# A hybrid transformer layer on eight cores: a written-out step order with GDN and S5 ahead of all attention, and feed-forward weights in 0.5 MB transfers, two at a time

## The chip, the cores and the metric

The kernel runs on all 8 cores of one Trainium2 chip. Each core has its own TensorE (PE, with its weight loads shown as PEld), VectorE (DVE), ScalarE (ACT), GpSimdE (POOL) and a SyncE (SP) that issues the transfers; each computes 64 of the 512 output rows and exchanges nothing with the others. The metric is the device time of one execution, in microseconds, of the slowest core.

## The reference

One layer over x of 512 tokens by 1024, in float32. A normalised x is projected by one matrix to the inputs of four mixers. Their outputs (4 x 256 columns) go through `w_out`, the residual is added, and a gated feed-forward net with a causal convolution follows:

```python
proj = rmsnorm(x, norm1_g) @ w_in
o_a = gated_deltanet(a_q, a_k, a_v, a_z, a_a, a_b, ...)   # 4 heads of 64, chunks of 64 tokens, a 64x64 triangular solve per chunk
o_b = moba_attention(m_q, m_k, m_v)                       # 4 heads of 64; at 512 tokens plain causal attention
o_c = mla_attention(c_q, c_kv, c_kr, ...)                 # 4 heads, 64 + 32 rotated columns
o_d = s5_ssm(s_u, ...)                                    # diagonal complex recurrence, gelu, gated linear unit
x = x + concatenate([o_a, o_b, o_c, o_d]) @ w_out
gate, val = split(causal_dwconv(rmsnorm(x, norm2_g) @ ffn_w_up, ffn_conv_w))   # d_ff 2816, 3 taps
return rmsnorm(x + (silu(gate) * val) @ ffn_w_down, final_norm_g)
```

## The kernel before

Every core receives a frame of 512 tokens that ends with its own 64 (zeros ahead of the first tokens), runs the recurrences over the whole frame, and attention, `w_out` and the feed-forward net for its last 66 tokens alone (64 and a halo of 2). All matrices are float32; a matmul of the trace appears as two instructions, each with a weight load.

**One list sets the order of all engines.** `ORDER` (L518 to L565) is a list of steps, and each engine runs through it in turn and issues what it has to do in that step. A step that waits holds up everything behind it on its engine. `proj` and `evac` steps fill a PSUM bank with a projection (`k0`, `uA`, `mk0`, `zm`, ...) and empty it; projections use two banks in turn, so each waits until the one two before it is emptied. The steps of the gated delta net (GDN) are, for each of two pairs of heads, `gkk`, `gkq`, `gv`, then six levels of a blocked triangular inverse (`m1`, `m2`), `yt`, `guw`, `gpt`, seven chunk steps `rec`, and `gws`, `gfin`, `gout`, `gfac`, `gouT`. The S5 steps are `z`, `horner`, `bu`, `scan`, `y`, `gelu`, `glu`. An attention head u (0 to 3 moba, 4 to 7 mla) takes `score`, `diag`, `pt`, `pv`. `out` k multiplies one 128-row piece of the mixed outputs by `w_out` and accumulates all eight pieces in two banks. `woven` mixes the two GDN chains with the list `FILL` and the attention steps by the rates in `PACE`; some attention steps and six of the eight `out` steps therefore come between GDN steps, and the last `out` steps come after them.

**Weights** lie in units of 2 MB (128 partitions x 16 KB). Units 0 to 5 hold the projections, 6 and 7 `w_out`, units 8 to 24 (`U_FFN0` on) the feed-forward net in the order of `FFN_ORDER`: up0 up1 up2 up3 down0 up4 up5 down1 up6 up7 down2 up8 up9 down3 up10 down4 down5, the last one half full. Units 0 to 7 take turns in the three slots of `ring`. The 17 feed-forward units take turns in nine slots (`FFN_SLOTS`): the S5 tables (`rot` and `s5w`), the S5 buffer, the ring slot of unit 5, three slots in the GDN buffers, the frame `hT`, and the two other ring slots. SP issues the units in order (L613 to L632), one 2 MB transfer for each (two of 1 MB in the S5 tables), and waits before each until what lay in its slot has been used (`slot_free`): the S5 `y` product for the first two, both pairs' last GDN step for all three GDN slots, the last `pv` for `hT`, the `out` products for the ring. No limit is set on the number of transfers under way. Ahead of unit 8 SP also waits for the rotated MLA key (`krot`) and loads the 66 rows of x for the residual into `utok`.

**Feed-forward.** `up_group` (L1000) is 64 matmuls of 128 x 64 by 66 columns, `down_part` (L1022) 8 of 64 x 512 for a full unit. PE waits for a unit's landing ahead of its first matmul. VectorE and ScalarE do the convolution and the gate; the two PSUM banks for `up` are used in turn.

**The rotated MLA key** is formed by three VectorE operations of 32 x 512 at the end of the `mlaq` step (L1460 to L1462), and GpSimdE copies it to the other three heads (L1799). In the S5 `scan` step VectorE runs two scans and four products, and GpSimdE adds them to two sums (L1793, L1794) when all four are done.

Of the kernel before, what the change touches and what calls it, by code (L numbers as in the profile page):

```python
# [18 lines left out]
ALU = mybir.AluOpType  # L19
# [4 lines left out]
RING = 3  # L24
# [37 lines left out]
MIX_ORDER = [6, 7, 2, 3, 4, 5, 0, 1]  # L62
# [41 lines left out]
WARM = 3  # L104
WUQ, WUKV, WGLU = 2 * D, 3 * D, 3 * D + 512
# [120 lines left out]
def hybrid_core(nc, a):  # L226

    ctx = ExitStack()
    with ctx:
# [131 lines left out]
        gain = rstd  # L361
        y_sb = gkv[:].rearrange("p j t -> p (j t)")[:, JF * OWN:JF * OWN + L]
# [5 lines left out]
        FFN_SLOTS = [S_S5, S_S5BUF, U_LATE % RING, S_GDN, S_GDN + 1, S_GDN + 2, S_FRAME, U_OUT0 % RING,  # L368
# [4 lines left out]
        def bank(b, n=L, at=0):  # L373
# [13 lines left out]
        slot_loaded = [sem(f"weights_loaded{s}") for s in range(RING + 6)]  # L387
        first_loaded = [sem(f"first_tile_loaded{m}") for m in range(3)]
# [29 lines left out]
         magz_ready) = (sem(n) for n in (  # L418
# [3 lines left out]
            "glu_gate", "s5_mixed", "scan_decay"))  # L422
# [75 lines left out]
        def steps(plan):  # L498

            out = []  # L500
            for name in plan:
                out += [(name.split()[0], int(name.split()[1]))] if " " in name else tile(name)
            return out

        def chain(p):
            levels = [(s, (p, l)) for l in range(1, LEVELS) for s in ("m1", "m2")]
            return ([("gkk", p), ("gkq", p), ("gv", p), ("m1", (p, 0))] + levels + [("yt", p), ("guw", p), ("gpt", p)]
                    + [("rec", (p, c)) for c in range(NCH - 1)] + [("gws", p), ("gfin", p), ("gout", p), ("gfac", p), ("gouT", p)])

        def woven(main, fill):  # L510

            out, n = [], 0
# [27 lines left out]
        for u in range(2 * H):  # L540
            fill += [("pt", u)]
            if u:
                fill += [("pv", u - 1)]
# [1282 lines left out]
```

## Time and profile before

| | us |
|---|---|
| median of 3 runs | 341.06 (337.29 to 345.22) |
| the profiled execution, its time | 339.2 |
| its span on the slowest core (core 6) | 337.4 |
| spans of the eight cores | 328.8 to 337.4 |
| PE busy on core 6 | 293.2 (87%) |

The span runs from the first to the last instruction of a core; the execution's time lies 1.8 us above it. In the rows further down, each digit of an engine's line is the busy share of one fortieth of the span (8.4 us) in tenths. A row of the instruction view gives start, duration, engine and line, what is written from what, the number of instructions merged, and in brackets the idle time before and what ended it; "issue" there means that the profile shows nothing that the engine waited for.

### The profile page before, as it was taken

To read this page: it belongs to the slowest core of one execution; us is meant where nothing else is said; L and a number is where in the kernel's file an instruction comes from. 1 tells how busy PE (TensorE), PEld (TensorE's weight loads), DVE (VectorE), ACT (ScalarE), POOL (GpSimd) and SP (SyncE) were. 2 spreads that over 40 slices of the span, in tenths; PEclk is the share of its full clock that TensorE was granted. 3 is DMA by queue.
4 is the path that set the end of the run, shared out by engine and by line. 5 is a ranking of instruction groups with operands and counts; after the bars stand their busy time and mean duration, and the time that the engine had idled before them with its cause. 6 is when DMAs were issued, how large, how long until landed. Compare 5 with 4: busy or idle time off the path is not lost.

```text
span 337.4 us, 8972 instructions; the slowest of 8 cores (328.8 to 337.4 us)
## 1 busy us (share of the span) xinstructions
PE 293.2 (87%) x3988; PEld 212.9 (63%) x3988; DVE 140.3 (42%) x354; ACT 111.7 (33%) x243; POOL 56.5 (17%) x120
## 2 busy tenths in 40 slices
PE   5899999989989999999999299999895577969693
PEld 2344644667778865768996274776885557747470
DVE  1788659613542126532316914434223322334231
ACT  2524943843420301223436328324131201121113
POOL 9310293197010000000705320000000000000000
PEclk9599999999979999999999969599997979999799
DMA  6999352250000015001607007950699999999931
GB/s 118 324 347 317 131 193 57 68 183 2 0 2 2 2 68 183 2 2 33 219 2 253 0 0 229 323 231 3 223 313 327 334 319 328 355 355 340 355 163 31
DMA packets 6405, 56.85 MB, mean 168 GB/s; under 512 B 864, under 2 KB 864, under 8 KB 2912
## 3 DMA queue, kind: packets, MB, share of 16 engines
q1 hardware_dynamic: 6368, 56.30, 51.0%
q8 instruction: 31, 0.51, 0.6%
q14 instruction: 6, 0.05, 0.1%
HBM read 56.03 MB, written 0.26 MB: 167 GB/s over the span
## 4 chain that ended last, share of the span: by engine, by line
PE 75%; DVE 8%; issue 7%; ACT 5%; DMA 2%; POOL 1%; SPq 0%; DVEq 0%; ACTq 0%; POOLq 0%
PE ps L643 71%; PE ps L748 3%; DMA hT<-frame 2%; DVE q L1457 1%; DVE arena L1508 1%; DVE arena L1605 1%; DVE arena L1602 1%; ACT L1056 1%; DVE magz L1661 0%; PE ps L714 0%; DVE gkv L1340 0%; DVE arena L1595 0%; DVE arena L1503 0%; POOL arena L1780 0%; POOL arena L1786 0%
## 5 line engine op out<-in xcount | busy, mean ns | idle before, releaser
L643 PE MATMUL ps<-hT,ring 128*64 128x66 f32 (+2 forms) x432 | 74.2, 350 | 3.1 <-DMA ring<-weights 2.2
L643 PEld LDWEIGHTS ps<-hT,ring 128*64 128x64 f32 (+1 forms) x432 | 35.6, 154 | 32.8 <-issue 25.6
L643 PEld LDWEIGHTS ps<-arena 128*64 128x64 f32 (+1 forms) x828 | 35.2, 146 | 18.2 <-issue 11.0
L643 PE MATMUL ps<-arena 128*64 128x64 f32 (+1 forms) x828 | 40.3, 235 | 6.6 <-DVE gkv L1547 6.6
L643 PE MATMUL ps<-ring,hT 128*128 128x256 f32 x128 | 30.4, 386 | 0.0
L1310 ACT ACTIVATE magz<-const,vec 128x64 f32<-128x64 f32 x44 | 11.7, 336 | 49.2 <-DVE const L1655 49.2
L1528 DVE TENSOR_TENSOR arena<-ps,const 128x512 f32<-128x512 f32 x12 | 8.3, 692 | 44.5 <-PE ps L643 44.5
L643 PEld LDWEIGHTS ps<-ring,hT 128*128 128x128 f32 x128 | 23.6, 190 | 5.0 <-issue 1.7
L643 PE MATMUL ps<-mok,arena 128*64 128x66 f32 x640 | 21.5, 226 | 5.7 <-issue 5.6
L1063 ACT ACTIVATE arena<-ps 64x512 f32<-64x512 f32 x24 | 14.1, 589 | 34.6 <-PE ps L748 34.3
L643 PEld LDWEIGHTS ps<-mok,arena 128*64 128x64 f32 x640 | 21.0, 141 | 6.8 <-issue 6.5
L1655 DVE TENSOR_TENSOR const<-ps,gate 128x264 f32<-128x264 f32 x11 | 4.8, 432 | 47.3 <-PE ps L643 40.6
L1661 DVE SCALAR_TENSOR_TENSOR magz<-const,vec,magz 128x64 f32<-128x64 f32 x88 | 18.2, 280 | 13.3 <-ACT magz L1310 13.3
L643 PE MATMUL ps<-mok,ring 128*64 128x66 f32 x384 | 13.8, 237 | 4.1 <-issue 4.1
L643 PEld LDWEIGHTS ps<-mok,ring 128*64 128x64 f32 x384 | 13.7, 152 | 5.2 <-issue 5.2
L748 PE MATMUL ps<-const,arena 128*64 128x128 f32 x96 | 13.4, 286 | 0.9 <-DVE arena L1537 0.6
L748 PEld LDWEIGHTS ps<-const,arena 128*64 128x64 f32 x96 | 10.7, 116 | 4.1 <-issue 2.7
L643 PE MATMUL ps<-arena,gkv 128*64 128x512 f32 x48 | 13.2, 683 | 0.0
L1757 POOL MEMSET arena<- 128x528 f32 x1 | 0.5, 537 | 63.6 <-ACT su L1140 63.6
L1537 DVE TENSOR_TENSOR arena<-arena,ps 128x512 f32<-128x512 f32 x10 | 6.9, 686 | 9.9 <-PE ps L643 9.9
L1277 ACT ACTIVATE hT<-ps,smx 66x512 f32<-66x512 f32 x8 | 5.5, 683 | 15.6 <-DVE smx L1628 15.6
L1627 DVE TENSOR_REDUCE smx<-ps 66x1 f32<-66x512 f32 x8 | 5.5, 686 | 12.1 <-PE ps L643 12.1
(292 smaller groups left out, 440.6 us busy)
## 6 DMA issues: line engine op xcount, KB each, us to landing
ring<-weights SPq DMA_DIRECT2D x11, 2048.0 KB, 21.0
arena<-weights SPq DMA_DIRECT2D x8, 2048.0 KB, 28.3
hT<-weights SPq DMA_DIRECT2D x2, 2048.0 KB, 32.1
hT<-frame SPq DMA_DIRECT2D x8, 256.0 KB, 8.2
ring<-weights SPq DMA_DIRECT2D x4, 512.0 KB, 9.8
rot<-weights SPq DMA_DIRECT2D x2, 1024.0 KB, 22.9
s5w<-weights SPq DMA_DIRECT2D x2, 1024.0 KB, 26.0
const<-constants SPq DMA_DIRECT2D x1, 1610.0 KB, 15.0
```

The costliest lines, as they stand in the source:

```text
L643: return pe.matmul(out, lhsT, rhs, start=start, stop=stop)
L748: ins = pe.transpose(YT[:, c, :], s["X"][:, c], ident)
L1056: act.preload_act_table_set("natural_log_exp_and_others")
L1063: act.activation(half(blocks_of[p]["Y"], e)[:, :, e, :], YT[:, :, CH * e:CH * e + CH], ACT.Copy).then_inc(invT_ready[p], 1)
L1277: act.activation(prob[u % PROBS], bank(6 + u % 2)[0:WIN], ACT.Exp, bias=smx[:, 1, u:u + 1], scale=SCALE[m], accum_out=smx[:, 2, u:u + 1]). ...
L1310: act.activation(conv[g % 2][:, m], up_sb[g % 2][:, m, HALO:WIN], ACT.Copy, scale=V("taps", 2 * 2 * JF + tile_of(g, m))).then_inc(up_tap, 1)
L1457: ins = dve.tensor_tensor(q96[HD:MLA_QK, h], r1[32 * h:32 * h + 32], r2[32 * h:32 * h + 32], ALU.add)
L1528: dve.tensor_tensor(s["M1"], ps3(4 + p), mask, ALU.mult).then_inc(m1_ready[p], 1)
L1537: dve.tensor_tensor(s["X"], s["X"], ps3(4 + p), ALU.subtract).then_inc(x_ready[p], 1)
L1627: link(dve.reduce_max(smx[:, 0, u:u + 1], bank(6 + u % 2)[0:WIN], axis=AX.X))
L1655: dve.tensor_tensor(up_sb[g % 2], up, rstd_row.unsqueeze(1).broadcast_to([P, 4, WIN]), ALU.mult).then_inc(up_scaled, 1)
L1661: dve.scalar_tensor_tensor(t, up_sb[g % 2][:, m, tap:tap + OWN], V("taps", 2 * JF * tap + m // 2 * JF + 2 * g + m % 2), t, ALU.mult, ALU.a ...
```

## The change

The rates and the fill list give way to a text, `WEAVE`, in which all steps from the first inverse level on stand in their order; the projection `uA:4` there means four of its eight parts. In it the GDN and S5 steps and the projections come first, and the attention steps from the end of the second GDN pair on; the pieces of `w_out` are numbered so that GDN and S5 pieces come first. The rotated MLA key becomes a step of its own (`krope`, in place in `misc`), early on, and the copies to all four heads another (`kcopy`). The S5 `scan` step is divided in three. Of the GDN slots, the first waits for the first pair alone; `hT` and a ring slot change places in the order of slots. A feed-forward unit is transferred as four parts of 0.5 MB, counted in turn by two semaphores of its slot, and SP waits ahead of each part for the landing of the part two before it (`AHEAD = 2`). PE waits for both semaphores of a unit. Ahead of unit 8 SP waits for the end of `mlaq` in place of `krot`.

```diff
@@ -59,16 +59,22 @@
-MIX_ORDER = [6, 7, 2, 3, 4, 5, 0, 1]
-FILL = ["bt", "lt0", "lt1", "lt2", "lt3", "uA", "uB", "z 0", "mk0", "z 1", "mk1", "su", "cq", "horner 0", "bu 0",
-        "css", "zm", "bu 1", "kvss", "cqn 0", "scan 0", "mlaq", "mlak0", "mlak1", "y 0", "gelu 0",
-        "mlavA", "mlavB", "glu 0", "glu 1", "score 0", "score 1", "diag 0", "score 2", "diag 1"]
-LEAD = 0
-PACE = (0.0, 0.114, 0.339, 0.424, 0.552, 0.625, 0.714, 0.803, 1.0)
+MIX_ORDER = [0, 1, 6, 7, 2, 3, 4, 5]
+WEAVE = """
+m1.0.1 bt gkk.1 lt0 m2.0.1 lt1 uA:4 gkq.1 uA m1.0.2 lt2 gv.1 lt3 krope.0 uB:2 m2.0.2 uB:2 m1.1.0 uB:2
+m1.0.3 uB:2 m1.1.1 z.0 su m2.0.3 m2.1.1 z.1 mk0:2 m1.0.4 horner.0 m1.1.2 mk0:2 m2.0.4 mk0:1 m2.1.2 mk0:2
+m1.0.5 mk0:1 m1.1.3 cq m2.0.5 css m2.1.3 bu.0 yt.0 kvss m1.1.4 bu.1 zm:1 guw.0 zm:1 m2.1.4 zm:1 gpt.0 zm m1.1.5 scan.0 rec.0.0 mk1:2
+m2.1.5 scan.1 rec.0.1 mk1:1 yt.1 scan.2 mk1:1 rec.0.2 mk1:1 cqn.0 guw.1 rec.0.3 mk1:1 rec.0.4 mk1:2 rec.0.5 mlaq gpt.1 y.0 rec.0.6 gelu.0 mlak0 rec.1.0
+mlak1 rec.1.1 kcopy.0 glu.0 glu.1 mlavA gws.0 rec.1.2 mlavB gfin.0 rec.1.3 gout.0 score.0 rec.1.4 gfac.0
+score.1 rec.1.5 gouT.0 score.2 diag.0 rec.1.6 out.2 gws.1 out.3 gfin.1 gout.1 gfac.1
+pt.0 diag.1 score.3 out.0 pt.1 pv.0 gouT.1 diag.2 score.4 out.1 pt.2 pv.1 diag.3 score.5
+pt.3 pv.2 diag.4 score.6 out.4 pt.4 pv.3 diag.5 score.7 out.5
+pt.5 pv.4 diag.6 pt.6 pv.5 diag.7 pt.7 pv.6 out.6 pv.7 out.7
+"""
@@ -102,6 +108,8 @@
+PART = D
+AHEAD = 2
@@ -359,13 +367,14 @@
...
+        swapped = mix[0:32].rearrange("p k t -> p (k t)")[:, 0:L]
-        FFN_SLOTS = [S_S5, S_S5BUF, U_LATE % RING, S_GDN, S_GDN + 1, S_GDN + 2, S_FRAME, U_OUT0 % RING,
+        FFN_SLOTS = [S_S5, S_S5BUF, U_LATE % RING, S_GDN, S_GDN + 1, S_GDN + 2, U_OUT0 % RING, S_FRAME,
@@ -385,6 +394,7 @@
...
+        slot_odd = [sem(f"odd_parts_loaded{s}") for s in range(RING + 6)]
@@ -477,10 +487,15 @@
+        transfers = [(1, 0) if u < U_FFN0 else (2, 2) if u < UNITS - 1 else (1, 1) for u in range(UNITS)]
         def loaded(u):
-            return slot_loaded[slot_of[u]], 16 * len(slots[slot_of[u]]) * turn[u]
+            return slot_loaded[slot_of[u]], 16 * sum(transfers[v][0] for v in range(u + 1) if slot_of[v] == slot_of[u])
+        def odd_loaded(u):
+            return slot_odd[slot_of[u]], 16 * sum(transfers[v][1] for v in range(u + 1) if slot_of[v] == slot_of[u])
@@ -495,69 +510,38 @@
...
+        def planned(text):
+            steps, parts = [], {}
+            for word in text.split():
+                name, _, n = word.partition(":")
+                step, *args = name.split(".")
+                if args:
+                    args = tuple(int(x) for x in args)
+                    steps.append((step, args[0] if len(args) == 1 else args))
+                    continue
+                first, whole = parts.get(name, 0), PARTS.get(name, 1)
+                parts[name] = min(first + int(n or whole), whole)
+                steps += [("proj", (name, i)) for i in range(first, parts[name])]
+                if parts[name] == whole:
+                    steps.append(("evac", name))
+            return steps
+        ORDER += [("gkk", 0)] + tile("ckv")[5:] + [("silu", "k1"), ("silu", "v1")] + tile("mvA")[:3] + [("gkq", 0)]
+        ORDER += tile("mvA")[3:] + [("gv", 0), ("s5pow", 0), ("gnorm", 1)] + tile("mvB")[:3] + [("m1", (0, 0))] + tile("mvB")[3:5]
+        ORDER += planned(WEAVE)
+        UNIT_FREE = {0: [done("k1")], 1: [done("ckv")], 2: [done("uB")], 3: [done("mk1")], 4: [done("zm")],
@@ -569,7 +553,7 @@
             first = {S_FRAME: [(pv_done, 2 * H)], S_S5: [(y_ps, 1)], S_S5BUF: [(y_ps, 1)]}
-            first.update({S_GDN + n: [(late_dve[p], MIXED) for p in range(PAIRS)] for n in range(3)})
+            first.update({S_GDN + n: [(late_dve[p], MIXED) for p in range(1 if n == 0 else PAIRS)] for n in range(3)})
@@ -610,21 +594,26 @@
+            sent = []
             for u in range(1, UNITS):
                 for s, n in slot_free(u):
                     sp.wait_ge(s, n)
                 if u == U_FFN0:
-                    sp.wait_ge(krot, 1)
+                    sp.wait_ge(*used("mlaq"))
                     sp.dma_start(x2T.rearrange("p k t -> p (k t)"), a["window"]).then_inc(s_win, 16)
-                pieces = slots[slot_of[u]]
-                n = UNIT // len(pieces)
-                for i, piece in enumerate(pieces):
-                    m = n if u < UNITS - 1 else min(n, D * (JF - DPU * (DOWNS - 1)) - n * i)
-                    if m > 0:
-                        sp.dma_start(piece[:, 0:m], a["weights"][u][:, n * i:n * i + m]).then_inc(loaded(u)[0], 16)
+                if u < U_FFN0:
+                    sp.dma_start(slot(u), a["weights"][u]).then_inc(loaded(u)[0], 16)
+                    continue
+                parts = sum(transfers[u])
+                for n in range(parts):
+                    landed, whole = odd_loaded(u) if n % 2 else loaded(u)
+                    if len(sent) >= AHEAD:
+                        sp.wait_ge(*sent[-AHEAD])
+                    sp.dma_start(weights_at(u, PART * n, PART), a["weights"][u][:, PART * n:PART * n + PART]).then_inc(landed, 16)
+                    sent.append((landed, whole - 16 * ((parts - 1 - n) // 2)))
@@ -954,8 +943,7 @@
                     if u == H:
                         pe.wait_ge(*used("mlak1"))
                         pe.wait_ge(*used("mlaq"))
-                        pe.wait_ge(krot, 1)
-                        pe.wait_ge(kcopy, H - 1)
+                        pe.wait_ge(kcopy, H)
@@ -999,6 +987,7 @@
             def up_group(g, u):
                 pe.wait_ge(*loaded(u))
+                pe.wait_ge(*odd_loaded(u))
@@ -1456,10 +1446,11 @@
                             ins = dve.tensor_tensor(q96[HD:MLA_QK, h], r1[32 * h:32 * h + 32], r2[32 * h:32 * h + 32], ALU.add)
                         ins.then_inc(free, 1)
-                        dve.wait_ge(*used(name))
-                        dve.tensor_tensor(ropet[0:32, 0], misc[0:32], C("ropec", hi=32), ALU.mult)
-                        link(dve.tensor_tensor(ropet[0:32, 1], misc[32:64], C("ropes", lo=32, hi=64), ALU.mult))
-                        dve.tensor_tensor(k96[HD:MLA_QK, 0], ropet[0:32, 0], ropet[0:32, 1], ALU.add).then_inc(krot, 1)
+                elif step == "krope":
+                    dve.tensor_tensor(swapped, misc[32:64], C("ropes", lo=32, hi=64), ALU.mult)
+                    link(dve.tensor_tensor(misc[0:32], misc[0:32], C("ropec", hi=32), ALU.mult))
+                    dve.tensor_tensor(misc[0:32], misc[0:32], swapped, ALU.add).then_inc(krot, 1)
@@ -1595,15 +1586,18 @@
                 elif step == "scan":
-                    dve.wait_ge(rot_sum, 1)
-                    dve.wait_ge(magz_ready, 1)
-                    mz = magz[:].rearrange("p s t -> p (s t)")
-                    for r in range(2):
-                        ins = dve.tensor_tensor_scan(rotated[:, r], mz, rotated[:, r], 0.0, ALU.mult, ALU.add)
-                    link(ins)
-                    for m, (r, t) in enumerate(((0, rotc), (1, rots), (0, rots), (1, rotc))):
-                        ins = dve.tensor_tensor(prod[:, m], rot4[:, r], t[:, :, 0:WIN], ALU.mult)
-                    ins.then_inc(unrot, 1)
+                    if arg == 0:
+                        dve.wait_ge(rot_sum, 1)
+                        dve.wait_ge(magz_ready, 1)
+                        mz = magz[:].rearrange("p s t -> p (s t)")
+                        for r in range(2):
+                            dve.tensor_tensor_scan(rotated[:, r], mz, rotated[:, r], 0.0, ALU.mult,
+                                                   ALU.add).then_inc(scanned, 1)
+                    else:
+                        dve.wait_ge(scanned, 2)
+                        both = ((0, 0, rotc), (1, 1, rots)) if arg == 1 else ((2, 0, rots), (3, 1, rotc))
+                        for m, r, t in both:
+                            dve.tensor_tensor(prod[:, m], rot4[:, r], t[:, :, 0:WIN], ALU.mult).then_inc(unrot, 1)
@@ -1789,16 +1783,18 @@
                 elif step == "scan":
-                    pool.wait_ge(unrot, 1)
-                    pool.tensor_tensor(prod[:, 0], prod[:, 0], prod[:, 1], ALU.add).then_inc(xs_ready, 1)
-                    pool.tensor_tensor(prod[:, 2], prod[:, 2], prod[:, 3], ALU.subtract).then_inc(xs_ready, 1)
-                elif step == "evac" and arg == "mlaq":
-                    pool.wait_ge(xs_ready, 2)
+                    if arg:
+                        pool.wait_ge(unrot, 2 * arg)
+                        m, op = ((0, ALU.add), (2, ALU.subtract))[arg - 1]
+                        pool.tensor_tensor(prod[:, m], prod[:, m], prod[:, m + 1], op).then_inc(xs_ready, 1)
+                        pool.wait_ge(xs_ready, arg)
+                elif step == "kcopy":
                     pool.wait_ge(krot, 1)
-                    for h in range(1, H):
-                        copy(k96[HD:MLA_QK, h], k96[HD:MLA_QK, 0]).then_inc(kcopy, 1)
-                        pool.wait_ge(kcopy, h)
+                    pool.wait_ge(*done("mlaq"))
+                    for h in range(H):
+                        copy(k96[HD:MLA_QK, h], misc[0:32]).then_inc(kcopy, 1)
+                        pool.wait_ge(kcopy, h + 1)
```

## Rows read from the trace of the kernel before

**Rows 1.** The page: GB/s in 40 slices.
```profile
GB/s 118 324 347 317 131 193 57 68 183 2 0 2 2 2 68 183 2 2 33 219 2 253 0 0 229 323 231 3 223 313 327 334 319 328 355 355 340 355 163 31
```

**Rows 2.** By stages: length, busy (count) of PE, PEld, DVE, ACT, POOL; clock; DMA; GB/s.
```profile
187.90:200.00 12.10, 5.54 (x25) 4.40 (x26) 6.59 (x13) 2.96 (x5) 4.39 (x5) 0.72 0.00 0
...
242.30:331.70 89.40, 69.97 (x1528) 58.15 (x1528) 26.12 (x111) 18.38 (x61) 0.00 (x0) 0.94 0.91 310
331.70:337.40 5.70, 0.28 (x4) 0.20 (x4) 0.75 (x1) 1.10 (x4) 0.00 (x0) 0.93 0.20 46
237.00:324.80 87.80, 67.64 (x1611) 59.04 (x1607) 25.24 (x104) 16.46 (x55) 0.00 (x0) 0.94 0.96 328
```

**Rows 3.** PE's instructions in the feed-forward stage.
```profile
246.27 2.00 PE L643 MATMUL ps<-mov,ones 128*128 128x66 f32 x16
...
256.86 5.38 PE L643 MATMUL ps<-mok,ring 128*64 128x66 f32 x121 [4.12 <-issue]
...
291.03 3.92 PE L643 MATMUL ps<-mok,ring 128*64 128x66 f32 x127
...
315.01 2.76 PE L643 MATMUL ps<-mok,arena 128*64 128x66 f32 x62 [3.71 <-issue]
...
325.76 3.60 PE L643 MATMUL ps<-hT,gkv 128*64 128x512 f32 x15
329.68 1.90 PE L643 MATMUL ps<-ring,gkv 128*64 128x512 f32 x7 [0.32 <-DVE gkv L1666]
```

**Rows 4.** The page: PE's instructions, and the queue of instruction packets (count, MB, share).
```profile
PE 293.2 (87%) x3988; PEld 212.9 (63%) x3988; DVE 140.3 (42%) x354; ACT 111.7 (33%) x243; POOL 56.5 (17%) x120
...
q8 instruction: 31, 0.51, 0.6%
```

**Rows 5.** The same queue inside the pause that ends at 256.86.
```profile
q8 instruction: 1, 0.02, 2.1%
```

**Rows 6.** SP's transfers around the feed-forward stage.
```profile
201.67 0.44 SPq L627 DMA_DIRECT2D rot<-weights  x1
...
236.96 1.28 SPq L627 DMA_DIRECT2D arena<-weights  x3
```

**Rows 7.** PE's instructions: two pauses ahead of attention on core 6; core 0's first up-projection.
```profile
94.16 0.68 PE L643 MATMUL ps<-gq,arena 128*64 128x64 f32 x8 [2.20 <-DVE arena L1508]
...
194.46 0.48 PE L643 MATMUL ps<-arena 128*64 128x64 f32 x4 [6.57 <-DVE gkv L1547]
...
235.96 0.69 PE L643 MATMUL ps<-mok,rot 128*64 128x66 f32 x16 [1.21 <-DVE mok L1647]
```

**Rows 8.** Stages behind these pauses, columns as in rows 2.
```profile
94.00:98.00 4.00, 3.84 (x34) 3.08 (x36) 1.37 (x4) 0.96 (x2) 1.23 (x2) 0.57 0.01 4
194.40:199.60 5.20, 5.14 (x23) 4.00 (x24) 0.28 (x1) 0.38 (x1) 1.68 (x3) 0.50 0.00 0
```

**Rows 9.** VectorE in the second pause.
```profile
189.07 2.88 DVE L1457 TENSOR_TENSOR q<-utok 32x66 f32<-32x66 f32 x4
...
193.40 0.68 DVE L1462 TENSOR_TENSOR hT<-utok 32x512 f32<-32x512 f32 x1
```

**Rows 10.** A 2 MB transfer alone, cores 7 and 6: issue; clock, DMA, GB/s behind.
```profile
174.71 0.33 SPq L627 DMA_DIRECT2D ring<-weights  x1
174.70:175.60 0.90, 1.00 0.00 0
...
176.31 0.33 SPq L627 DMA_DIRECT2D ring<-weights  x1
176.30:178.50 2.20, 1.00 0.03 7
178.50:186.50 8.00, 1.00 0.80 265
```

**Rows 11.** Transfers of one stretch each: KB, us from issue to landing.
```profile
ring<-weights SPq DMA_DIRECT2D x1, 2048.0 KB, 8.8
...
out<-gkv SPq DMA_DIRECT2D x2, 128.0 KB, 2.3
```

More of the change, by code:

```diff
@@ L417, in hybrid_core @@
          bu_ps, rot_prod, rot_sum, apart_ready, unrot, xs_ready, y_ps, yd_ready, gelu_ready, glu_ps, glu_sig, s5mix,
-         magz_ready) = (sem(n) for n in (
+         magz_ready, scanned) = (sem(n) for n in (
             "s5_by_scalar", "s5_by_vector", "decay_powers", "rotations", "powers", "b_blocks", "c_blocks",
@@ L496, in tile @@
             return [("proj", (name, i)) for i in range(PARTS.get(name, 1))] + [("evac", name)]
[L498 to L512, printed above, removed]
-            for m, step in enumerate(main):
-                out.append(step)
-                part, rest = divmod((m + 1) / len(main) * (len(PACE) - 1), 1)
-                part = int(part)
-                share = PACE[part] + rest * (PACE[min(part + 1, len(PACE) - 1)] - PACE[part])
-                upto = round(len(fill) * share)
-                out += fill[n:upto]
-                n = upto
-            return out
-        def side_by_side(first, second):
-            out = []
-            for m in range(max(len(first), len(second))):
-                out += first[m:m + 1] + second[m:m + 1]
-            return out
+        def planned(text):
[13 more added lines that the diff above has]
+            return steps
         ORDER = [("rms", 0)] + tile("misc")[:8] + [("s5coef", 0), ("rmssum", 0), ("evac", "misc"), ("norm", 0), ("rows", 0)]
@@ L534, in hybrid_core @@
         ORDER += [("gates", 0), ("evac", "qss"), ("s5mag", 0)] + tile("ckv")[:5]
-        c0, c1 = chain(0), chain(1)
-        ORDER += [c0[0]] + tile("ckv")[5:] + [("silu", "k1"), ("silu", "v1")] + tile("mvA")[:3] + [c0[1]]
-        ORDER += tile("mvA")[3:] + [c0[2], ("s5pow", 0), ("gnorm", 1)] + tile("mvB")[:3] + [c0[3]] + tile("mvB")[3:5]
+        ORDER += [("gkk", 0)] + tile("ckv")[5:] + [("silu", "k1"), ("silu", "v1")] + tile("mvA")[:3] + [("gkq", 0)]
+        ORDER += tile("mvA")[3:] + [("gv", 0), ("s5pow", 0), ("gnorm", 1)] + tile("mvB")[:3] + [("m1", (0, 0))] + tile("mvB")[3:5]
         ORDER += [("gates", 1)] + tile("mvB")[5:]
-        fill = steps(FILL)
[L540 to L543, printed above, removed]
-            if u == 1:
-                fill += [("out", MIX_ORDER.index(6)), ("out", MIX_ORDER.index(7))]
-            if u > 1 and u % 2:
-                fill += [("out", MIX_ORDER.index(2 + u // 2 - 1))]
-            if u + 3 < 2 * H:
-                fill += [("score", u + 3)]
-            if u + 2 < 2 * H:
-                fill += [("diag", u + 2)]
-        fill += [("pv", 2 * H - 1)]
-        ORDER += woven(c0[4:4 + LEAD] + side_by_side(c0[4 + LEAD:], c1), fill)
-        ORDER += [("out", MIX_ORDER.index(k)) for k in (0, 5, 1)]
+        ORDER += planned(WEAVE)
         OUTS = [arg for step, arg in ORDER if step == "out"]
```

4 lines of the change are left out of this document (2 added, 2 removed).

## The prediction

> **What bounds the kernel now.** I read the page's slices first, then the busy time by stages, then PE's instructions and SP's transfers in the stages where the two do not fit. Three things are to be seen.
>
> First, the traffic is very uneven. In the slices between 84 and 200 us the DMA engines move little, and from 237 us to 325 us they run without a pause [rows 1, 2]. The feed-forward weights are 16.5 units of 2.1 MB, 34.6 MB; only three units (6.3 MB) are fetched from 201.7 us on, when S5's `y` frees its slots, and the others start at 236.96, when the second GDN pair is done [rows 6]. At 328 GB/s a part of 0.524 MB takes 1.60 us in that stretch [rows 2].
>
> Second, the feed-forward stage takes 89.4 us (242.3 to 331.7), and PE is busy for 70.0 of it [rows 2]. Its own work is less: eleven up-projections of 3.92 us or somewhat less, since neighbours overlap, five and a half down-projections of 3.60, and 2.0 us for the sums of squares [rows 3], 65 us in all. The pauses are marked "issue": six of 1.9 to 4.1 us, of which the longest and one more are shown [rows 3]. The weights had landed: nothing in the rows is released by a DMA. Some 127 matmuls lie from one pause to the next or a multiple of that, each with its weight load; 7976 PE instructions came in 31 packets of 16 KB, 257 each [rows 4], and such a packet lies inside the pause that I opened [rows 5]. So PE waits for its own instructions, whose packets stand behind weights on a saturated DMA engine.
>
> Third, the two are close. The last weights land at about 324.8 and PE ends its last product at 331.6 [rows 2, 3]. Without the pauses the transfers would be the bound, and the gain some 5 us.
>
> Ahead of attention PE loses little: 2.20 us at 92 and 6.57 at 188 [rows 7], each followed by a stretch at a granted 0.57 and 0.50, that is mostly 1.2 GHz where it had 2.4 before [rows 8]. That costs 0.43 x 4.0 + 0.50 x 5.2 = 4.3 us more.
>
> **The change, part by part.** *Order on PE.* No step's work changes. `uA:4` now stands in the pause at 92. The pause at 188 is made by VectorE, which works on the MLA query (2.88 us) and the rotated key (three operations of 0.68) ahead of the `rec` that PE wants [rows 9]; the key's 2.0 us go to about 104 us, where VectorE is free, and `rec` steps stand between the parts of `scan`. So 13.1 us of waits and slow clock are taken out. Following the new list with the old durations I meet new waits on PE: 0.8 us where ScalarE, in the `zm` step with two table loads, comes late to an inverse; 1.6 us at `mlavA`, which needs a bank that ScalarE empties only after `gelu`; about 1 us at `gouT.0` and some tenths in the last heads. These 3.5 us are an estimate; 0 and 13 are its ends. Attention itself is now alone, but a head's scores come at least two heads ahead of its `pt`, so PE stays filled. The first up-projection began at 235.96 on core 0 [rows 7], which stands for the seven cores that did not have core 6's late start; it moves to about 236 - 13.1 + 3.5 = 226, between 223 and 236. The GpSimdE copies of the key (`kcopy`) come after `mlaq`, some 20 us ahead of the first MLA head: nothing.
>
> *When the weights can start.* The `w_out` units now wait for `mk1`. At 187.9 PE had done all that the new list puts before the end of `mk1`, and `mlaq` and one of `mlak0`/`mlak1` besides (3.2 us); less the first pause and its slow clock (2.2 + 1.7) `mk1` ends near 181. Both units then go out, 4.2 MB, about 13 us at the rate above and 1 to 2 us of start: the queue is full until 196. By then `mlaq`, `gpt.1` and `y`, some 5 us of PE's work behind `mk1`, are done, VectorE has ended `mlaq` at about 188, and they have opened the feed-forward slots, for which SP waits next, so the weights follow without a gap from 196. They need slots: the fourth unit at about 216 (first pair done near 200), the fifth and sixth from 223 (second pair near 208), the seventh from 237 (first `w_out` half near 210), the ninth at 250 (last `out` near 225), the tenth from 257 (first up-projection done near 230). Each is open some 12 us or more ahead. So the stream never stops for a slot, and the order of the steps on PE is worth nothing more by itself than this early start.
>
> *Two parts under way.* There are 66 parts. The new wait sits on SP; what is queued behind it is only further transfers, and PE waits for a unit as soon as it comes late. The price per part is what no row shows, so I bound it. Below: 1.60 us, if the second part covers the gap that the first leaves [rows 2]; the best slices, 355 GB/s [rows 1], would be 1.48. Above: the first bytes of a transfer alone come 0.9 us after its issue on core 7 and 2.2 on core 6 [rows 10]. A 2 MB transfer alone takes 8.8 us [rows 11] and 6.4 of these at 328 GB/s, so 2.4 us are fixed. Two parts in turn then take 2.4 + 1.6 us, 2.0 us each; with a fixed part of 1.6 us or less the second part hides it. Five of the eight cores start as core 7 does in most such transfers and three as core 6 (one of each in rows 10), so I take a value near the lower end, 1.70 us, and keep 1.48 to 2.1.
>
> The Trainium skill ("DMA: Bandwidth & Descriptors", Bandwidth) speaks against the change: it asks for transfers of 1 MiB or more for 75% of peak. No row here has 0.5 MB transfers in a closed loop; by that rule a part would take an estimated 2.0 us, and the sum would be that of the first rival.
>
> *Sum, on the profiled execution (339.2).* Last landing 196 + 66 x 1.70 = 308.2. The last product of 1.9 us follows [rows 3], then the tail of 5.7 us as before [rows 2]: span 315.8. With the 1.8 us between span and time, **317.6, I say 318**. The median of the runs shown is 341.06, 1.9 us above this execution; I leave that out, for the transfers that now set the end start well ahead of PE's slow stretches, which made part of the spread. PE's own work would end at 226 + 65 = 291, so 17 us of pauses would be hidden.
>
> **The rivals.** *The loop of two is too short.* If each part pays 2.5 us for start and landing, core 6's 2.2 [rows 10] and something for the signal, the price is (2.5 + 1.6) / 2 = 2.05: last landing 331, time 341, no change. If a part moves alone at the 265 GB/s of such a transfer [rows 10], it takes 2.0 us of flow, and the price is 2.25: 196 + 148.5 + 9.4 = 354, slower. It decides from 2.16 us a part on (over 348). For it: three of the eight cores start late, and the slowest core counts. Against: those starts follow an idle queue, and with 330 GB/s for all cores the limit is shared, so a core that waits leaves its part to its neighbour.
>
> *The instruction packets still come late.* If the pauses and the slow clock behind them stay as they are, the stage takes its 89.4 us from 226 on: 315.4 + 5.7 + 1.8 = 323. For it: the engines stay saturated. Against: at most two parts of 32 KB then stand ahead of a packet on one engine, where several units of 128 KB did. The Trainium skill ("Runtime: NRT & Kernel Launch", Instruction fetch mechanics) calls the cost of crossing a 16 KB block mostly hidden; in rows 3 it is not, and were the pauses something else, this is the time that would come.
>
> *PE becomes the bound.* At 1.48 us the weights land at 293.7, and PE ends at about 293 to 296 with some rest of pauses: 303 to 305.
>
> *The change doesn't do what it says.* If the new list made waits that eat all 13 us, the first up-projection would come at 236 and PE's own work end at 301, still before the last landing; `mk1` would come later with it, by a few microseconds at most, and the time be some 322.
>
> **How the numbers follow.** A measurement of this kernel can tell about 2% from no change: below 334.2 is faster, above 347.9 slower. Forecast with its neighbours (1.58 to 1.90 us a part, 310 to 331): 0.50. Packets late, or waits in the list: 0.12, both near 323. PE the bound: 0.16. The loop too short: 0.22, of which 0.13 lie between 334 and 348, and 0.09 above. So faster 0.78, same 0.13, slower 0.09. The range of 8 in 10 reaches from 304 to 341; it leaves out a part of the fastest case and what lies above 2.05 us a part.
>
> **What would show it.** In the changed profile the 40 slices should show traffic without a gap from about 182 us to about 308, at some 300 GB/s; SP's waits should be almost all for its own transfers; PE should start its first up-projection near 226 and be released in the feed-forward stage by DMA, not by "issue". The pauses at 92 and 188 should be gone. I am wrong if the rate in the loop lies outside 250 to 340 GB/s, if SP still waits long for PE after 200 us, or if a new pause of several microseconds stands among the GDN steps.

## The result and the profile after

The changed kernel takes 379.81 us (median) against 341.14 us for the kernel before on the same chip: 1.116 of it, 95% interval 1.102 to 1.129. It is slower by 39 us where I had forecast 23 us less. The profiled execution took 377.9 us, its slowest core (7) has a span of 376.1. Some executions of any of these kernels take some per cent longer with cores at a lower clock; the ratios and intervals here leave them out, the medians, and the profiles of e1 and e2, do not.

The page's rows for the span, the DMA traffic in 40 slices of 9.4 us, the chain that ended last, and three groups of transfers (count, KB, median us from issue to landing):

```profile
span 376.1 us, 9034 instructions; the slowest of 8 cores (368.6 to 376.1 us)
...
DMA  7998150600006000000697777776676786767671
GB/s 208 326 273 302 30 193 22 204 2 2 0 2 221 7 2 2 2 4 2 211 280 217 222 219 207 214 220 208 209 208 206 206 212 179 203 148 230 203 215 28
...
DMA 46%; PE 44%; ACT 3%; DVE 2%; issue 1%; SPq 1%; DVEq 0%
...
arena<-weights SPq DMA_DIRECT2D x32, 512.0 KB, 5.0
ring<-weights SPq DMA_DIRECT2D x24, 512.0 KB, 5.2
hT<-weights SPq DMA_DIRECT2D x6, 512.0 KB, 5.1
```

Beside [rows 1] the shape is as I had drawn it, traffic without a gap from the twentieth slice to the end; the height is not. Some 210 GB/s stand where the kernel before had 313 to 355, and the DMA engines are mostly 6 to 7 tenths busy. By the last three rows a part lands 5.0 to 5.2 us after its issue; with two under way that is 2.5 to 2.6 us a part, where the sum has 1.70. The last weights land at 360 to 367 us on the eight cores.

The rows that answer to [rows 6] and [rows 7], SP's and PE's instructions, and to [rows 2] (windows before attention, and the feed-forward stage):

```profile
181.39 0.80 SPq L607 DMA_DIRECT2D ring<-weights  x2
186.86 0.33 SPq L605 DMA_DIRECT2D utok<-window  x1
...
228.05 0.69 PE L632 MATMUL ps<-mok,rot 128*64 128x66 f32 x16 [1.22 <-DVE mok L1641]
...
257.47 4.78 PE L632 MATMUL ps<-mok,arena 128*64 128x66 f32 x82 [5.22 <-issue]
...
80.00:104.00 24.00, 24.00 (x247) 20.09 (x246) 11.62 (x19) 8.44 (x16) 3.42 (x6) 1.00 0.01 1
181.00:200.00 19.00, 17.21 (x211) 10.72 (x210) 7.36 (x26) 12.43 (x26) 2.53 (x4) 1.00 0.92 272
200.00:205.00 5.00, 5.00 (x95) 4.35 (x95) 1.93 (x8) 1.47 (x4) 0.00 (x0) 0.66 0.73 225
228.10:370.30 142.20, 87.71 (x1528) 66.08 (x1528) 26.03 (x110) 18.25 (x59) 0.00 (x0) 0.80 0.70 199
```

PE is busy in all of 80 to 104 us and in 17.2 of the 19 us from 181, at a clock of 1.00 in both: the two pauses of [rows 7] and the slow stretches behind them are gone. In their place stand two shorter waits, 0.99 us at 191 and 0.80 at 199, and behind them six of the eight cores run at 0.50 for 3.4 to 6.9 us (on this one from 200.7 to 204.1, inside the third window). The first up-projection starts at 228.05 on this core, 224.9 to 230.0 on the eight. The stage behind it lasts 142 us where it lasted 89.4, with 55 us of PE's time in pauses. The view marks these "issue" too. But eleven of them, 3.1 to 6.5 us long and 53 us in all on this core, end 0.09 us after the landing of a part of the unit that PE reads next: "issue" does not exclude a wait for a transfer. What PE waits for is told by the chain too, in which one weight transfer releases the next:

```profile
226.75 5.01 DMA arena<-weights
231.78 4.93 DMA arena<-weights
...
236.73 5.28 DMA arena<-weights
...
329.21 5.48 DMA arena<-weights
334.71 5.64 DMA arena<-weights
...
361.99 8.34 PE ps L632 x24
```

From 222 to 361 us it consists of such pieces of 4 to 7 us and of nothing else of size but 2.5 us at 292.6, in which SP issues two other loads. Each piece is one of two parts in turn, so the chain shows half of the parts.

### The profile page after: what moved, and what is told of

Read it like the earlier page. It is cut to its first block, busy times and chain, and to the rows that moved or that the text cites. A ratio compares the mean times of both kernels' runs of the same rounds, so it can differ in the third digit from the quotient of the medians.

```text
span 376.1 us, 9034 instructions; the slowest of 8 cores (368.6 to 376.1 us)
## 1 busy us (share of the span) xinstructions
PE 305.4 (81%) x3988; PEld 216.3 (58%) x3988; DVE 141.7 (38%) x354; ACT 112.4 (30%) x243; POOL 58.1 (15%) x121
## 4 chain that ended last, share of the span: by engine, by line
DMA 46%; PE 44%; ACT 3%; DVE 2%; issue 1%; SPq 1%; DVEq 0%
PE ps L632 41%; DMA arena<-weights 22%; DMA ring<-weights 14%; DMA rot<-weights 5%; DMA hT<-weights 3%; PE ps L737 3%; DMA hT<-frame 1%; DMA s5w<-weights 1%; ACT arena L1053 1%; ACT L1046 1%; PE ps L703 1%; DVE hT L1368 1%; SPq L621 0%; DVE q L1447 0%; DVE gkv L1330 0%
## 5 line engine op out<-in xcount | busy, mean ns | idle before, releaser
L632 PEld LDWEIGHTS ps<-arena 128*64 128x64 f32 (+1 forms) x828 | 32.9, 142 | 10.9 <-issue 8.0
L632 PE MATMUL ps<-arena 128*64 128x64 f32 (+1 forms) x828 | 37.8, 230 | 0.3 <-ACT arena L1053 0.3
L632 PE MATMUL ps<-mok,arena 128*64 128x66 f32 x640 | 25.2, 251 | 14.0 <-issue 14.0
L632 PEld LDWEIGHTS ps<-mok,arena 128*64 128x64 f32 x640 | 24.5, 166 | 16.2 <-issue 16.2
L632 PE MATMUL ps<-mok,ring 128*64 128x66 f32 x512 | 20.4, 253 | 13.5 <-issue 13.5
L632 PEld LDWEIGHTS ps<-mok,ring 128*64 128x64 f32 x512 | 19.8, 167 | 15.6 <-issue 15.6
L632 PE MATMUL ps<-arena,gkv 128*64 128x512 f32 x48 | 15.6, 804 | 9.5 <-issue 9.5
L632 PEld LDWEIGHTS ps<-arena,gkv 128*64 128x64 f32 x48 | 5.5, 181 | 16.8 <-issue 16.8
L632 PE MATMUL ps<-hT,gkv 128*64 128x512 f32 x24 | 7.9, 807 | 6.5 <-issue 6.5
L1528 DVE TENSOR_TENSOR arena<-arena,ps 128x512 f32<-128x512 f32 x10 | 6.8, 686 | 12.5 <-PE ps L632 12.5
L632 PE MATMUL ps<-mok,rot 128*64 128x66 f32 x128 | 6.4, 251 | 6.2 <-issue 5.0
```

Of the source, the lines that this page charges most:

```text
L632: return pe.matmul(out, lhsT, rhs, start=start, stop=stop)
L1528: dve.tensor_tensor(s["X"], s["X"], ps3(4 + p), ALU.subtract).then_inc(x_ready[p], 1)
```

## The experiments

Theory A: the loop is too short. What a part pays from issue to landing is not hidden by one other part. Rival B: 0.5 MB parts, with their 4 KB packets, are slow at any depth. Rival C: the new order, or weights that move beside attention, cost the time. "Last landing" is that of the last weights on the eight cores of the profiled run.

| run | time, us | of before (95%) | us from issue to landing | last landing |
|---|---|---|---|---|
| changed kernel: two of 0.5 MB | 379.81 | 1.116 (1.102 to 1.129) | 5.0 | 360 to 367 |
| e4: old order with this loop | 385.69 | 1.133 (1.125 to 1.142) | 5.0 | 368 to 376 |
| e3: new order, whole units | 329.39 | 0.966 (0.960 to 0.972) | 22 to 25 | 301 to 306 |
| e9: one of 0.5 MB | 482.14 | one run | 4.1 | 468 to 472 |
| e5: three of 0.5 MB | 347.34 | two runs | 6.4 | 328 to 335 |
| e1: four of 0.5 MB | 331.50 | 0.969 (0.962 to 0.976) | 7.4 | 314 to 321 |
| e2: 0.5 MB, no limit | 331.47 | 0.977 (0.965 to 0.989) | 18 | 308 to 311 |
| e6: two of 1 MB | 328.69 | 0.966 (0.959 to 0.972) | 7.2 | 309 to 316 |
| e11: e3, spread | 327.91 | 0.971 (0.962 to 0.981) | as e3 | 300 to 305 |
| e12: e6, spread | 335.56 | 0.993 (0.987 to 0.998) | as e6 | 312 to 315 |
| e10: e3, wide products | 369.14 | 1.085 (1.068 to 1.102) | 13 to 15 | 296 to 319 |
| e13: e3, less traffic | 322.60 | 0.945 (0.932 to 0.957) | - | 275 to 282 |

**The order alone, and the loop alone (e3, e4).** In e3 the new list stays and the limit goes; in e4 the kernel before gets the loop.

```
-PART = D
-AHEAD = 2
+PART = 4 * D
+AHEAD = 999                                 # e3, on the changed kernel
...
+                    if len(sent) >= AHEAD:      # e4, on the kernel before: AHEAD = 2, PART = D
+                        sp.wait_ge(*sent[-AHEAD])
```

> The changed kernel with its new order and its early weights, but without the loop: feed-forward weights go out as whole 2.1 MB units (two halves for the slot in two pieces), as many as have a free slot, as in the kernel before. Theory A (a loop of two 0.5 MB parts is too short: 5.0 us from issue to landing, two under way, so 2.5 us a part; the new order itself gains): weights at 6.4 us a unit from about 196 us land by 302 to 305; PE begins at 226 with 65 us of own work and up to 24 us of instruction pauses: 308 to 325 us, 0.91 to 0.96 of the kernel before. Rival C (the new order, or weights that run beside attention, cost the time): no faster than before, 341 us or more, and the FFN stage or the attention stage of this run is long in itself.

> The kernel before with its old order, and only the loop added: feed-forward weights in 0.5 MB parts, at most two under way. Theory A: three units are fetched from 202 us on (up to 12 parts), the other 54 parts from about 237 us at 2.5 us each: last landing 372, time 381 (375 to 392), 1.10 to 1.15 of before. Rival C (the order is to blame): 341, as before.

The loop takes back more than the order gives, in either order: 385.7 against 341.9 us in the old one, 379.8 against 329.4 in the new. The order, with the earlier start of the weights that comes with it, gains 12 us with whole units. Rival C falls: no run shows a price of moving weights beside attention. In e3 the page has 306 to 347 GB/s from the 24th slice on, and two silent slices near the end:

```profile
DMA  6999334080000061000000699999999999997001
GB/s 117 346 345 350 117 103 155 2 256 2 0 2 2 2 216 44 2 2 2 2 3 2 204 308 311 340 328 347 328 342 344 317 345 336 342 336 306 2 2 32
```

But e3 came out 4 us above its range, although its weights have landed 13 to 19 us before PE ends. What holds PE there is the question of the last four runs.

**How deep, how large (e1, e6, then e9, e5, e2).** Only the two constants change: AHEAD 4; AHEAD 2 with PART 2 * D; AHEAD 1; 3; 999. (In e1, e6, e9, e5 and e4 each part in flight has a semaphore of its own; in e2, as in e3, all parts of a slot count on one.)

> The changed kernel with four parts of 0.5 MB under way in place of two, nothing else. Theory A (a fixed 5.0 us a part, spread over what is under way): 5.0/4 = 1.25 us is below the 1.60 us of a saturated stretch, so 1.60 to 1.70 us a part, 300 GB/s or more, last landing 302 to 310: 310 to 325 us, depending on how much of the instruction pauses returns. Rival B (0.5 MB parts with 4 KB packets are slow at any depth): 2.4 to 2.5 us a part, 205 to 215 GB/s, time 370 to 380. Rival C: above 341.

> The changed kernel with two parts under way as before the edit, but of 1 MB. Theory A: of the 5.0 us of a 0.5 MB part about 3.4 are fixed (5.0 less 1.6 of flow); a 1 MB part takes 3.4 + 3.2 = 6.6 us, two under way give 3.3 us a part, hardly above the 3.2 us of flow: last landing near 305 to 310, time 312 to 325. Rival B (packet size decides): 8 KB packets lie between the 4 KB rate (208 GB/s) and the 16 KB rate (328): about 260 GB/s, 4.0 us a part, last landing 330, time 340.

> The changed kernel with one 0.5 MB part under way in place of two: a part by itself. Three cases. If a part alone takes 2.4 us of fixed time and 1.6 of flow, as the prediction took them from a 2 MB transfer alone: 4.0 to 4.1 us a part, last landing about 466, time 475; then the 5.0 us in the loop of two come from sharing. If the whole 5.0 us of a part are fixed: 66 x 5.0 = 330, last landing 526, time 536. If the loop of two was limited by the flow of 4 KB packets and not by what is under way (rival B in its strong form): 2.5 us a part again, time 380.

> The changed kernel with three 0.5 MB parts under way. Measured so far: 5.0 us from issue to landing with two under way, 7.3 with four. If each further part under way adds the same (1.15 us), three give 6.15 us, 2.05 us a part: last landing 331, time 340. If a part's 5.0 us are fixed until the flow is full: 1.67 us a part, last landing 306 to 310, time 320 to 330.

> The changed kernel with 0.5 MB parts and no limit on what is under way except free slots. With four parts under way a part took 1.81 to 2.0 us, not the 1.60 of whole units. Theory A (too little under way, still at four): 1.60 to 1.70 us a part as with whole units, last landing 301 to 307, time 329, PE bound. Rival B (the 4 KB packets themselves cost the rest): 1.8 us or more a part again, last landing 313 to 320, time 328 to 332: the time hardly tells, the landing does.

One such group of transfers from each run, in the order e9, e5, e1, e6, e2 (columns as above):

```profile
arena<-weights SPq DMA_DIRECT2D x32, 512.0 KB, 4.1
```

```profile
arena<-weights SPq DMA_DIRECT2D x32, 512.0 KB, 6.4
```

```profile
arena<-weights SPq DMA_DIRECT2D x32, 512.0 KB, 7.4
```

```profile
arena<-weights SPq DMA_DIRECT2D x16, 1024.0 KB, 7.2
```

```profile
arena<-weights SPq DMA_DIRECT2D x32, 512.0 KB, 18.2
```

Divided by what is under way: 4.1, 2.5, 2.1 and 1.85 us a part for one to four of 0.5 MB, and 3.6 us for each MB with two of 1 MB. Without a limit the 66 parts take about 1.72 us each (196 to 310 us), whole units 1.62 by the same count. So theory A holds and B does not: with depth alone the same parts go from 4.1 to 1.72 us. What may be left for B is the last 0.1 us, for e2's landings lie between its two expectations.

A alone was too simple, too. I had expected 1.60 to 1.70 us with four, as if 5.0 us were fixed; they are not. A part by itself takes 4.1 us, the first case of e9's expectation to the tenth; each further part in flight adds 0.9 to 1.4 us to all of them. With three they land at 328 to 335 us (331 expected), and the time is 347 (340). e1 and e6 lie 4 to 6.5 us above their ranges, as e3 lies 4 above its own, and for the same reason (below).

The 4.1 us agree with 2.4 + 1.6; what they consist of does not. A part of e9 that is issued at 307.90 us and lands at 311.99, in three windows (core 7, columns as in [rows 2]):

```profile
307.90:308.80 0.90, 0.00 (x0) 0.00 (x0) 0.00 (x0) 0.00 (x0) 0.00 (x0) 0.50 0.00 0
308.80:311.70 2.90, 0.00 (x0) 0.00 (x0) 0.00 (x0) 0.00 (x0) 0.00 (x0) 0.50 0.57 181
311.70:311.99 0.29, 0.00 (x0) 0.00 (x0) 0.00 (x0) 0.00 (x0) 0.00 (x0) 0.50 0.00 0
```

Start and landing take 1.2 us, and the bytes flow for 2.9, at 181 GB/s and with the DMA engines 57% busy. By the trace's packets this holds on all eight cores: the first begins 0.93 to 0.96 us after the issue, and from the first to the last it takes 2.7 to 2.9 us (medians). All 16 engines work for less than 1 us of that; in its last 1.4 us their busy share falls from 0.8 to nothing. So a lone part of 0.5 MB does not flow at the 328 GB/s of a full queue.

In the changed kernel's second half SP's issues fall into pairs:

```profile
329.21 0.33 SPq L615 DMA_DIRECT2D arena<-weights  x1
330.38 0.33 SPq L615 DMA_DIRECT2D arena<-weights  x1
334.71 0.33 SPq L615 DMA_DIRECT2D arena<-weights  x1
...
340.41 0.33 SPq L615 DMA_DIRECT2D arena<-weights  x1
341.60 0.33 SPq L615 DMA_DIRECT2D arena<-weights  x1
```

Two go out 1.2 us apart, both land, and 4.3 us later the next two follow: a pair takes 5.5 to 5.7 us. But in the chain above the even stretches from 226.75 to 236.73 take 4.9 to 5.0, so pairing is a small part of it. e9's windows suggest that each step waits for the engines that are done last; no run tests that in the loop of two, and why a second part costs the first 0.9 us stays open.

**What holds PE once the weights are early (e10 to e13).** Theory D: the pauses marked "issue" are PE's instruction packets behind weights, as the prediction had it. e10 halves the instructions of an up-projection, e11 and e12 spread the down-projection's few among them, e13 takes traffic away: three quarters of each unit from the tenth on stay unloaded, so these are computed with stale weights.

```
-  ins = strips(bank(4 + g % 2, WIN, WIN * m), weights_at(...), h2T[:, k], k == 0, k == KD - 1)
+  ins = mm(bank(4 + g % 2, WIN, WIN * m), weights_at(...), h2T[:, k], k == 0, k == KD - 1)     # e10
...
+  for gens in (ups, downs, ups):      # e11, e12: a column block, a down product, a column block, ...
+      while gens and next(gens[0], "end") == "end": gens.pop(0)
...
+  f = m // 4 if u >= U_FFN0 + len(FFN_SLOTS) else m                                           # e13
+  sp.dma_start(weights_at(u, m * n, f), a["weights"][u][:, m * n:m * n + f])
```

> The kernel with the new order and whole 2.1 MB units (329.4 us, PE bound, weights landed at 301 to 306 us), with one edit on PE: each up-projection product takes its 128 weight columns in one matmul in place of two of 64, so a unit takes 64 matmuls and weight loads in place of 128 of each. Theory D (the pauses marked issue in the FFN stage are PE waiting for its 16 KB instruction packets): the stage needs about half as many packets, so 14 to 18 us of pauses fall to 7 to 9, and with PE's own work unchanged the time falls to about 320 (314 to 323), ended by weights at 303 at the earliest. Rival E (the pauses come from something that happens once per unit, and the packet count is a coincidence): the pauses stay at 14 to 18 us and the time at 329. PE's own work may change too: 64 matmuls of 66 rows behind weight loads of 128 columns; the duration of an up-projection without a pause (3.8 to 3.9 us before) will say so, and 11 times its change is taken out of the comparison.

> The kernel with the new order and whole units, with part of its traffic left out: the first nine feed-forward units are loaded whole, of the other seven and a half only a quarter (so the result is computed with stale weights in the rest); PE's work is the same. Traffic then ends at about 265 us in place of 303. Theory D (packets come late only behind weights): the pauses end with the traffic: before 265 us some 8 to 10 us, behind it under 2, and the time falls by the 6 to 9 us of pauses that stood behind it and a part of the slow clock, to 313 to 322. Rival G (PE outruns the fetching of its instructions whatever the traffic): pauses as before, 329. What the clock does behind the traffic is open: if it stays at 0.8, slowness of PE does not come from the pauses alone.

> The kernel with the new order and whole 2.1 MB units (329.4 us), with PE's feed-forward work only put in another sequence: the products of a down-projection are spread among the column blocks of the two up-projections beside it, so that the 16 KB instruction packets are used up evenly (about 5.4 us of work each in place of 3.9 us in the up-projections and much more in the down-projections). Same instructions, same transfers; only the unit of a down-projection is fetched one place earlier. Theory D (PE waits for instruction packets, which come late behind the weights): the pauses of 13 to 20 us before the weights have landed fall to 5 to 10, time 318 to 325. Rival E (the pauses belong to the units, or PE is held by the clock alone): pauses as before, 329. Rival F: the products that now stand earlier wait for their inputs (VectorE's gate products), 329 to 340.

> As the spread sequence, but with the loop of two 1 MB parts (328.7 us without the spread), whose queue in front of an instruction packet is short. In that loop a part takes 3.4 to 3.6 us, so the weights land at 309 to 316 whatever PE does. Theory D: pauses fall to 5 or less, PE ends when the weights do: 320 to 325, about the same as the spread sequence with whole units. If the weights alone set the end of the loop of two 1 MB parts, 325 to 329 as before.

PE's waits and instructions in e3, core 4: the six pauses, the last two of them, and the work behind; then the stage in two windows, cut where the weights have landed; last, the instruction queue inside the pause that ends at 276.04 (from 273.28 to 274.90).

```profile
PE ps L634 <- issue: 15.1, 6, 3.8
...
276.04 1.33 PE L634 MATMUL ps<-mok,ring 128*64 128x66 f32 x27 [2.76 <-issue]
...
291.81 0.70 PE L634 MATMUL ps<-mok,s5w 128*64 128x66 f32 x13 [1.91 <-issue]
...
301.94 4.61 PE L634 MATMUL ps<-mok,arena 128*64 128x66 f32 x128
...
230.00:302.00 72.00, 56.80 (x1233) 49.01 (x1235) 18.97 (x80) 12.85 (x43) 0.00 (x0) 0.85 0.99 336
302.00:321.00 19.00, 19.00 (x301) 12.89 (x297) 7.14 (x30) 5.41 (x16) 0.00 (x0) 0.81 0.01 4
...
q8 instruction: 1, 0.02, 3.6%
```

The trace's packets bear out theory D pause by pause. On e3's eight cores there are 59 pauses of over 0.5 us that are marked "issue" and do not end at a weight landing. In each of them PE goes on 1.2 to 1.6 us after the end of a 16 KB packet of that queue (0.9 in one; 1.4 is the median), though such packets come only every 7 us or so. In the kernel before all 55 such pauses end likewise, 0.7 to 1.7 us after a packet.

The same of e13, core 0:

```profile
PE ps L635 <- issue: 12.8, 5, 4.9
...
261.73 1.33 PE L635 MATMUL ps<-const,utok 128*64 128x128 f32 x10 [4.87 <-issue]
...
279.51 3.92 PE L635 MATMUL ps<-mok,ring 128*64 128x66 f32 x127
...
230.00:262.00 32.00, 19.49 (x513) 18.80 (x515) 9.53 (x40) 7.35 (x23) 0.00 (x0) 0.92 0.94 304
262.00:309.00 47.00, 46.78 (x987) 36.46 (x984) 16.67 (x70) 10.04 (x36) 0.00 (x0) 0.95 0.14 42
```

All of e13's five pauses lie where the weights flow at full rate; behind 262 us, where at most 137 GB/s come until 282 and next to none after, PE is busy for 46.8 of 47 us, and e3 has its last two pauses there. No core of e13 has a pause of this kind behind 262 us. The time falls by 7 us, by the ratios too, to the upper edge of what D gave, and rival G (PE outruns its fetching whatever the traffic) falls.

In e10 no pause for instructions is left, though the weights flow at 339 GB/s in core 7's window. PE's instructions on cores 7 and 0, and a window of each (columns as in [rows 2]):

```profile
235.38 7.31 PE L634 MATMUL ps<-mok,arena 128*128 128x66 f32 x64
242.53 7.31 PE L634 MATMUL ps<-mok,ring 128*128 128x66 f32 x64
...
240.00:260.00 20.00, 20.00 (x181) 18.50 (x181) 7.16 (x32) 4.13 (x16) 0.00 (x0) 1.00 1.00 339
...
245.02 13.86 PE L634 MATMUL ps<-mok,arena 128*128 128x66 f32 x64
...
240.00:260.00 20.00, 20.00 (x96) 20.00 (x95) 2.82 (x11) 3.84 (x11) 0.00 (x0) 0.50 0.96 317
```

That too speaks for D, but less cleanly: an up-projection takes 7.15 us from start to start in place of 3.8, so PE also asks for its packets more slowly. The halved count was meant to be one cause; it came with a second. The time is no use here: it is 37 us of longer products, and 0.50 of the clock on four cores.

The spread (e11) is a miss. Its pauses are 10.0 to 18.5 us on the eight cores, 12.5 to 19.8 in e3, and its 327.9 us are e3's within the intervals. Evening out the use of instructions does not help where the traffic around them stays; why not, these runs don't tell. In e12 it costs 7 us beside e6, and there the rows show why (core 7):

```profile
311.75 1.97 PE L638 MATMUL ps<-ring,gkv 128*64 128x512 f32 x4 [5.91 <-issue]
...
322.28 3.17 PE L638 MATMUL ps<-hT,gkv 128*64 128x512 f32 x8 [2.03 <-DVE gkv L1681]
```

On all eight cores PE waits 4.1 to 5.9 us, until 0.09 us after the landing of the last but one down-projection's weights, and 96 of the 128 instructions of the last up-projection now stand behind that wait; in e6 none do. Behind them PE waits 1.6 to 2.0 us more for VectorE's gate product, which it doesn't in e6.

## Why the prediction was wrong

**The step that failed** is "two parts under way": 1.70 us a part, with 1.48 and 2.1 as ends. It is 2.5 us. The pieces gave 4.0 for a part alone, and e9 measured 4.1, but that sum is right by luck: start and landing are 1.2 us and not 2.4, and the flow is 2.9 and not 1.6. The flow was taken from a stretch with the queue full, which a part by itself does not reach. The second failure was a model in which two parts don't slow each other: "two parts in turn then take 2.4 + 1.6 us, 2.0 us each". With a second one in flight each takes 5.0. And I went below my own 2.0, "with a fixed part of 1.6 us or less the second part hides it", because five cores of eight start early in [rows 10]. In e9 all eight start early (0.93 to 0.96 us) and the fixed part is below 1.6 us; by that reasoning 1.70 should have come, and 2.5 did. 66 parts x 0.8 us are 53 us more at the end: 308 + 53 = 361, and the landings are 360 to 367.

**The argument that made me lean low** was that the cores share one limit, "so a core that waits leaves its part to its neighbour". All eight cores wait alike: on each, SP's issues lie 2.5 us apart in the mean from 205 to 360 us, 206 to 213 GB/s, and none takes what its neighbours leave. Since the same eight cores move 331 to 339 GB/s each in e3 (230 to 300 us), each core's own loop is the limit, not what they share.

**The rival "loop of two is too short"** was the mechanism, with its deciding point (slower from 2.16 us a part) in the right place and its price too low: 2.05 and 2.25 where 2.5 came. I gave it 0.22. The Trainium skill's rule ("DMA: Bandwidth & Descriptors", Bandwidth: 1 MiB or more a transfer) spoke on the right side, and the 2.0 us estimated by it too lay short of the 2.5 measured. By the runs size alone is not what decides: the same 0.5 MB go at 1.72 us each when enough of them are under way, and two of 1 MB give about what four of 0.5 give (last landings some 5 us earlier, no difference in time).

**The order of the steps** came out as predicted. `w_out` went out at 181.39 (181 predicted), the first up-projection came at 225 to 230 (226), the two pauses are gone, and SP after 200 us waits for its own parts and not for PE. Of the 3.5 us of new waits, 1.6 at `mlavA` are 0.99 and 1 at `gouT.0` is 0.80; the slow stretch behind them on six cores I had left out. e3 prices the order together with the earlier weights: 12 us.

**"When the weights can start"** was right in its times and worth less than I thought. In e3 the weights land some 20 us earlier than before (301 to 306 us against 319 to 326), and PE's stage, from 230 to 321 us, is as long as before (91 against 89.4), only started earlier. But it is not worth nothing: landing at 324 as before, the weights would have ended the kernel at 324 + 1.9 + 5.7 + 1.8 = 333 in place of 329. That is an estimate; no run has the new order with the old start of the weights.

**"17 us of pauses would be hidden"** held for the changed kernel and would have failed in a faster one. That they are PE's instruction packets was read rightly, but the argument for it, "nothing in the rows is released by a DMA", does not carry: the view names no DMA in the changed kernel's waits for weights either. Pauses that do not end at a weight landing sum to nothing on any core with one part of 0.5 MB under way, to 0 to 4.0 us a core with two, 5.4 to 8.3 with three, 9.4 to 14.6 with four, 7.6 to 16.4 with two of 1 MB, and 12 to 17 with whole units. Fewer parts under way also make PE wait for weights, which gives its packets time, so these runs don't separate the two; e13 ends the pauses by taking traffic away, e10 by longer products. With a loop deep enough, the time is the 323 of the rival "the instruction packets still come late" and 6 us more, not my 318; in e3 PE's 65 us of work became 75.8 us of busy time (56.8 + 19.0), for its clock stands at 0.81 to 0.85.

So the pair of edits is one gain (the order, 12 us) and one loss (the loop, 50 us). e3, e6, e1 and e11, at 0.966 to 0.971 of the kernel before, keep the gain without the loss and beat both kernels; among these the runs show no difference.

## What to carry to other kernels

A limit on transfers under way is a division: latency over depth. Take the latency with the others in flight, not that of one transfer alone, and ask for a depth at which it falls below the flow time (here 5.0/2 = 2.5 us against 1.6); here two transfers of 1 MB bought what four of 0.5 MB did. Nor does the flow time of a full queue hold for a transfer that is nearly alone (2.9 us in place of 1.6). DMA engines that are 70% busy in a stretch that waits for weights were here the sign of a queue that runs dry, though the slices show traffic without a gap. A wait that the profile marks "issue" may be one for a transfer: compare its end with the landings. And before an earlier start of transfers is counted as a gain, look for the engine that ends the stage once the data are there.

## What the runs showed of the hardware

A 0.5 MB weight transfer (128 rows of 4 KB) took 4.1 us from issue to landing with no other of its core in flight, and 5.0, 6.4 and 7.4 us with one, two and three more (medians on each run's slowest core). That one more should cost a transfer 0.9 us while the engines are 70% busy I had not expected, nor that a lone one takes 2.7 to 2.9 us from its first packet to its last.

PE's pauses for instructions stop when the weights thin out to some 130 GB/s or less, with PE's work unchanged (e13), and PE goes on 1.4 us after the end of the late packet (e3). The Trainium skill ("Runtime: NRT & Kernel Launch", Instruction fetch mechanics) calls such a crossing mostly hidden: behind 262 us in e13 it is; beside 300 GB/s or more it cost e3 15.1 us in six pauses.

The granted clock is not explained by pauses alone. On four cores of e10 it fell to 0.50 (1.2 GHz) behind the wait of 1.22 us ahead of the first up-projection and was 0.50 throughout from 232 to 286 us, with PE busy in all of it; on the other four, behind the same wait, it stayed at 1.00 (2.4 GHz). In e3's core 4 it stood at 0.81, between the two levels, for the last 28 us with no pause for instructions in them, while on e13's core 0 it was 1.00 from 268 us to the last products. The 0.81 is no mean: the trace's clock records hold it as a value, and it comes to neighbouring cores together (each counted from its own span's start). In e3 it begins on cores 4 and 5 at 269.5 and 269.8 us, on 6 and 7 at 268.7 and 268.9, on 2 and 3 at 281.8 and 281.6, and never on 0 and 1; e13 and the changed kernel have none of it. What brings it stays open.
